# Moving operands and lower weights at other places within 256 bytes of SBUF

### What does this kernel compute?

```python
def first_block(...):            # 2 layers; x and ctx, 256 tokens each
    x   = x   + 0.5 * m2 * swiglu(modulate(rms_norm(x), ...), ffn1_w_gu, ffn1_w_down)
    ctx = ctx + 0.5 * ...                                   # the same weights
    ... attention, pooling and Fourier mixers on h @ w_in, then @ w_out
    x   = x   + 0.5 * m8 * swiglu(..., ffn2_w_gu, ffn2_w_down)
    # ctx takes no part after the mixers of the last layer
    return rms_norm(x) * final_gain

def second_block(x, ...):        # 4 layers; x alone
    for i in range(4):           # rglru, sgu, conv, rglru
        x = x + mixer(rmsnorm(x))
        x = x + square(relu(rmsnorm(x) @ mlp_w1[i])) @ mlp_w2[i]
    return rmsnorm(x) * final_norm_g
```

### What was edited?

Buffers can be given a place modulo 256 (`line`). Wide operands (`nh`, `nl`, `hh`, `hl`) lie at 128, narrow ones at 64: `bh`, `bl`, `oh`, `ol`, `mh`, `ml`, and new narrow names for the memory of `nh`, `nl` and `hh`, chosen by width. `whi` stays at 128. A slot of `wlo` is 64 bytes longer, of which nothing is used, so its four slots lie at 128, 192, 0 and 64. No instruction, transfer or wait is added or taken away.

```diff
+LINES = 256
+WIDE_AT = 128
+NARROW_AT = 64
...
-        def sb(name, shape, dt=F32):
+        def sb(name, shape, dt=F32, line=None):
             size = 4 * int(np.prod(shape[1:]))
             off = (place[0] + 31) // 32 * 32
+            if line is not None:
+                off += (line - off) % LINES
...
-        whi = sb("whi", [P, RING, SLOT], F32R)
-        wlo = sb("wlo", [P, RING, SLOT], F32R)
+        whi = sb("whi", [P, RING, SLOT], F32R, line=128)
+        wlo = sb("wlo", [P, RING, SLOT + 16], F32R, line=128)
+        place[0] -= 64
+        cvec = sb("cvec", [P, KD, 2])
...
-        nh = sb("nh", [P, KD, T], F32R)
-        nl = sb("nl", [P, KD, T], F32R)
+        nh = sb("nh", [P, KD, T], F32R, line=WIDE_AT)
+        lower_at = place[0]
+        nl = sb("nl", [P, KD, T], F32R, line=WIDE_AT)
...
-        hh = sb("hh", [P, NF * T], F32R)
-        hl = sb("hl", [P, NF * T], F32R)
+        hh = sb("hh", [P, NF * T], F32R, line=WIDE_AT)
+        hl = sb("hl", [P, NF * T], F32R, line=WIDE_AT)
+        place[0] = common
+        nh_s = sb("nh_s", [P, KD, T], F32R, line=NARROW_AT)
+        place[0] = lower_at
+        nl_s = sb("nl_s", [P, KD, T], F32R, line=NARROW_AT)
+        n_hi = {T: nh, S: nh_s}
+        n_lo = {T: nl, S: nl_s}
+        place[0] = mixer
+        hs_both = sb("hs_both", [P, 2 * NF * S], F32R, line=NARROW_AT)
...
-        bh = sb("bh", [P, KD, S], F32R)
+        bh = sb("bh", [P, KD, S], F32R, line=NARROW_AT)
...          # bl, oh, ol, mh, ml likewise
-                    one = mm3(dst0, at0, k, nh[:, k, 0:w], nl[:, k, 0:w], k == 0, k == KD - 1)
+                    one = mm3(dst0, at0, k, n_hi[w][:, k, 0:w], n_lo[w][:, k, 0:w], k == 0, k == KD - 1)
...          # every use of nh, nl and of narrow hh likewise
-                dve.tensor_tensor(wlo[:, r, :], raw[:, PLACE["main", at] % RING, :], whi[:, r, :].bitcast(F32),
+                dve.tensor_tensor(wlo[:, r, 0:SLOT], raw[:, PLACE["main", at] % RING, :], whi[:, r, :].bitcast(F32),
```

More of the change, by code:

```diff
@@ L226, in build @@
         common = place[0]
-        nh = sb("nh", [P, KD, T], F32R)
-        nl = sb("nl", [P, KD, T], F32R)
+        nh = sb("nh", [P, KD, T], F32R, line=WIDE_AT)
+        lower_at = place[0]
+        nl = sb("nl", [P, KD, T], F32R, line=WIDE_AT)
         csil = sb("csil", [P, KD, 32])
-        cvec = sb("cvec", [P, KD, 2])
         mod = sb("mod", [P, DEPTH * N_MOD, KD, 2])
@@ L235, in build @@
         mixer = place[0]
-        hh = sb("hh", [P, NF * T], F32R)
-        hl = sb("hl", [P, NF * T], F32R)
-        hidden_s_end = mixer + 8 * NF * S
+        hh = sb("hh", [P, NF * T], F32R, line=WIDE_AT)
[8 more added lines that the diff above has]
+        hs_both = sb("hs_both", [P, 2 * NF * S], F32R, line=NARROW_AT)
+        hidden_s_end = place[0]
         place[0] = mixer
@@ L275, in build @@
         place[0] = common
-        bh = sb("bh", [P, KD, S], F32R)
-        bl = sb("bl", [P, KD, S], F32R)
-        oh = sb("oh", [P, NR, S], F32R)
-        ol = sb("ol", [P, NR, S], F32R)
+        bh = sb("bh", [P, KD, S], F32R, line=NARROW_AT)
+        bl = sb("bl", [P, KD, S], F32R, line=NARROW_AT)
+        oh = sb("oh", [P, NR, S], F32R, line=NARROW_AT)
+        ol = sb("ol", [P, NR, S], F32R, line=NARROW_AT)
         inv_row = sb("inv_row", [P, T])
@@ L282, in build @@
         second = place[0]
-        mh = sb("mh", [P, NM * S], F32R)
-        ml = sb("ml", [P, NM * S], F32R)
+        mh = sb("mh", [P, NM * S], F32R, line=NARROW_AT)
+        ml = sb("ml", [P, NM * S], F32R, line=NARROW_AT)
         gates_at = (nc.sbuf_usable_end - 4 * 2 * len(GATE_BLOCKS) * P) // 32 * 32
@@ L584, in joint_tiles @@
                     pe.wait_ge(nl_ready, c["nl"] - KD + k + 1)
-                    one = mm3(dst0, at0, k, nh[:, k, 0:w], nl[:, k, 0:w], k == 0, k == KD - 1)
+                    one = mm3(dst0, at0, k, n_hi[w][:, k, 0:w], n_lo[w][:, k, 0:w], k == 0, k == KD - 1)
                     if k == KD - 1:
                         one.then_inc(slots_done, 1)
-                    two = mm3(dst1, at1, k, nh[:, k, 0:w], nl[:, k, 0:w], k == 0, k == KD - 1)
+                    two = mm3(dst1, at1, k, n_hi[w][:, k, 0:w], n_lo[w][:, k, 0:w], k == 0, k == KD - 1)
                 two.then_inc(slots_done, 1)
@@ L603, in up4 @@
                             dst = bank(2 * u + half, w)
-                        src_h, src_l = (bh, bl) if mlp else (nh, nl)
+                        src_h, src_l = (bh, bl) if mlp else (n_hi[w], n_lo[w])
                         out_tile(dst, at + 2 * u + half, dyn, w, src_h, src_l)
@@ L659, in group @@
                             elif n > 1:
-                                out_tile(bank(2 * (q % 2) + n % 2, w), at + n, i * 8, w, nh, nl)
+                                out_tile(bank(2 * (q % 2) + n % 2, w), at + n, i * 8, w, n_hi[w], n_lo[w])
                             if n == 3 and done:
@@ L961, in mixer1 @@
                 pe.wait_ge(o_lo, c["og"])
-                short_down(f"out{l}", w, nh, nl, OUT_K, readies)
+                short_down(f"out{l}", w, n_hi[w], n_lo[w], OUT_K, readies)
             pe.wait_ge(consts_ready, 1)
@@ L1003, in _ @@
                 else:
-                    down(f"ffn2_down{l}", NF, S, hid(hh, S, S), hid(hh, S, S, NF * S), 1)
+                    down(f"ffn2_down{l}", NF, S, hid(hs_both, S, S), hid(hs_both, S, S, NF * S), 1)
             c["block2"] = 1
@@ L1251, in unit @@
                     act.activation(tmpa[:, u % 2, 0:w], bank(2 * (u % 2), w), ACT.Silu).then_inc(up_act, 1)
-                    dst = hh
+                    dst = hh if w == T else hs_both
                 if between:
@@ L1352, in o_upper @@
                     act.wait_ge(o_done, c["op"] + 2 * g + 2)
-                    act.activation(nh[:, t, s * S:(s + 1) * S], bank(4 + g % 2, S), ACT.Copy).then_inc(o_hi, 1)
+                    act.activation(n_hi[w][:, t, s * S:(s + 1) * S], bank(4 + g % 2, S), ACT.Copy).then_inc(o_hi, 1)
                 def exponent(u):
@@ L1373, in attention @@
                     act.wait_ge(side_done, 4 * l + m + 1)
-                    act.activation(nh[:, 4 + m, 0:w], bank(pool_at + m, w), ACT.Identity,
+                    act.activation(n_hi[w][:, 4 + m, 0:w], bank(pool_at + m, w), ACT.Identity,
                                    scale=vcol("pool_scale", 2 * l + m)).then_inc(side_hi, 1)
@@ L1377, in attention @@
                     act.wait_ge(side_done, 4 * l + m + 3)
-                    act.activation(nh[:, 6 + m, 0:w], bank(fft_at + m, w), ACT.Copy).then_inc(side_hi, 1)
+                    act.activation(n_hi[w][:, 6 + m, 0:w], bank(fft_at + m, w), ACT.Copy).then_inc(side_hi, 1)
                 turned(0)
@@ L1459, in _ @@
                 w = mix_w(l)
-                norm(w, MOD(l, 6), nh)
+                norm(w, MOD(l, 6), n_hi[w])
                 ffn_up(f"ffn2_up{l}", w, GROUPS.get(f"ffn2_up{l}", 0))
@@ L1696, in lower @@
                         last = dve.scalar_tensor_tensor(
-                            out=nl[:, m, part], in0=tmpb[:, m % 2, part], scalar=mod[:, ord_shift, m, s:s + 1],
-                            in1=nh[:, m, part].bitcast(F32), op0=ALU.add, op1=ALU.subtract)
+                            out=n_lo[w][:, m, part], in0=tmpb[:, m % 2, part], scalar=mod[:, ord_shift, m, s:s + 1],
+                            in1=n_hi[w][:, m, part].bitcast(F32), op0=ALU.add, op1=ALU.subtract)
                     last.then_inc(nl_ready, 1)
@@ L1790, in lower @@
             def lower(u, udyn, w, mlp, local, ldyn):
-                w, h, l_ = (T, mh, ml) if mlp else (w, hh, hl if w == T else hh)
+                if mlp:
+                    w, h, l_ = T, mh, ml
+                elif w == T:
+                    h, l_ = hh, hl
+                else:
+                    h = l_ = hs_both
                 dve.wait_ge(hid_hi, udyn + (u + 1))
@@ L1924, in o_lower @@
                     dve.wait_ge(o_hi, c["og"] + g + 1)
-                    dve.tensor_tensor(nl[:, t, part], bank(4 + g % 2, S), nh[:, t, part].bitcast(F32),
+                    dve.tensor_tensor(n_lo[w][:, t, part], bank(4 + g % 2, S), n_hi[w][:, t, part].bitcast(F32),
                                       ALU.subtract).then_inc(o_lo, 1)
@@ L1959, in attention @@
                     dve.wait_ge(side_hi, 4 * l + m + 1)
-                    dve.scalar_tensor_tensor(out=nl[:, 4 + m, 0:w], in0=bank(pool_at + m, w),
+                    dve.scalar_tensor_tensor(out=n_lo[w][:, 4 + m, 0:w], in0=bank(pool_at + m, w),
                                              scalar=vcol("pool_scale", 2 * l + m),
-                                             in1=nh[:, 4 + m, 0:w].bitcast(F32), op0=ALU.mult,
+                                             in1=n_hi[w][:, 4 + m, 0:w].bitcast(F32), op0=ALU.mult,
                                              op1=ALU.subtract).then_inc(side_lo, 1)
@@ L1965, in attention @@
                     dve.wait_ge(side_hi, 4 * l + m + 3)
```

(2 more changed lines are left out.)

### Where does the old version spend its time?

The page is one execution under the profiler, slowest core; times in us unless marked ns, Lnnn a source line. Parts: engine busy times, 40 slices in busy tenths (PEclk is TensorE's granted clock), DMA queues, the critical chain, the costliest instruction groups (busy, mean ns, idle before and its releaser), DMA issues. The chain is left out here.

```text
span 2879.9 us, 45663 instructions
## 1 busy us (share of the span) xinstructions
PE 2773.6 (96%) x17738; PEld 2475.4 (86%) x17738; DVE 1794.8 (62%) x2373; ACT 1186.0 (41%) x1717; POOL 197.6 (7%) x224
## 2 busy tenths in 40 slices
PE   7999999999999999999999988999999999998998
PEld 4888877778888788887789988999899999998998
DVE  4777545677752577723755478765575677569764
ACT  3232233543221323222554455545554445455543
POOL 0000012000000000001100023002100000013000
PEclk9999999999999999999999999999999999999999
DMA  6555422135552255533245533555355556543553
GB/s 247 190 181 189 153 97 74 33 120 181 185 166 96 85 185 183 188 103 105 74 172 185 189 122 123 171 191 180 121 175 192 173 184 211 191 157 106 167 194 125
DMA packets 120371, 443.70 MB, mean 154 GB/s; under 512 B 13440, under 2 KB 14848, under 8 KB 119616
## 3 DMA queue, kind: packets, MB, share of 16 engines
q1 hardware_dynamic: 119248, 431.38, 45.7%
q0 software_dynamic: 1008, 10.75, 1.0%
HBM read 441.03 MB, written 1.05 MB: 154 GB/s over the span
## 5 line engine op out<-in xcount | busy, mean ns | idle before, releaser
L1631 DVE TENSOR_TENSOR wlo<-raw,whi 128x1024 fp32r<-128x1024 f32 x672 | 828.4, 1236 | 611.1 <-ACT whi L1161 608.4
L1161 ACT ACTIVATE whi<-raw 128x1024 fp32r<-128x1024 f32 x672 | 706.9, 1054 | 670.4 <-PE ps L521 626.3
L519 PE MATMUL ps<-nh,whi 128*128 128x512 f32 (+1 forms) x1696 | 620.0, 366 | 19.3 <-DVE nl L1696 17.3
L520 PE MATMUL ps<-nl,whi 128*128 128x512 f32 (+1 forms) x1696 | 614.2, 362 | 0.0
L521 PE MATMUL ps<-nh,wlo 128*128 128x512 f32 (+1 forms) x1696 | 613.4, 362 | 0.0
L519 PE MATMUL ps<-bh,whi 128*128 128x256 f32 x1664 | 481.9, 290 | 10.6 <-DVE bl L1718 7.5
L520 PE MATMUL ps<-bl,whi 128*128 128x256 f32 x1664 | 472.1, 284 | 0.0
L521 PE MATMUL ps<-bh,wlo 128*128 128x256 f32 x1664 | 471.8, 284 | 0.0
L519 PEld LDWEIGHTS ps<-nh,whi 128*128 128x128 f32 x1696 | 323.9, 191 | 83.6 <-issue 29.4
L521 PEld LDWEIGHTS ps<-nh,wlo 128*128 128x128 f32 x1696 | 324.0, 191 | 49.1
L520 PEld LDWEIGHTS ps<-nl,whi 128*128 128x128 f32 x1696 | 324.2, 191 | 47.3 <-issue 0.5
(11 more groups left out here) (221 smaller groups left out, 3200.7 us busy)
## 6 DMA issues: line engine op xcount, KB each, us to landing
raw<-stream SPq DMA_DIRECT2D x800, 512.0 KB, 3.4
head<-stream SPq DMA_DIRECT2D x8, 1024.0 KB, 15.2
gates_w<-gate_in POOLq DMA_DIRECT2D x2, 3328.0 KB, 12.9
cst<-cst_in POOLq DMA_DIRECT2D x2, 1280.0 KB, 5.8
X<-x_in SPq DMA_DIRECT2D x1, 2048.0 KB, 8.2
out<-X SPq DMA_DIRECT2D x8, 128.0 KB, 2.0
fftw<-fftw_in POOLq DMA_DIRECT2D x2, 256.0 KB, 5.8
ws<-ws_in POOLq DMA_DIRECT2D x1, 512.0 KB, 4.1
```

Source lines behind the costliest of these rows:

```text
L519: pe.matmul(dst, w1, rhs_hi, start=start, stop=False)
L520: pe.matmul(dst, w1, rhs_lo, start=False, stop=False)
L1161: act.activation(whi[:, at % RING, :], raw[:, n % RING, :], ACT.Copy).then_inc(w_hi_ready, 1)
L1631: dve.tensor_tensor(wlo[:, r, :], raw[:, PLACE["main", at] % RING, :], whi[:, r, :].bitcast(F32), ALU.subtract).then_inc(w_ready, 1)
```

### How fast was the old version?

| | |
|---|---|
| median of 3 runs | 2880.02 us (2879.95 to 2881.08) |
| profiled execution | 2881.92 us, span 2879.9 us |
| granted clock, mean | 0.985 |
| TensorE (PE) busy | 2773.6 us, 96%, 17,738 matmuls |
| weight loads (PEld) busy | 2475.4 us, 86% |
| VectorE (DVE) busy | 1794.8 us, 62% |
| ScalarE (ACT) busy | 1186.0 us, 41% |
| DMA | 443.70 MB, mean 154 GB/s |

### What was expected?

TensorE, busy 96% of the span, was taken to bound the kernel. 2880 less 27 us (narrow) and 3 us (wide) gave 2850 us; the prediction was 2848 us, between 2805 and 2882.

### Did it help?

New time over old: 0.998, so close to no change.

The changed kernel takes 2875.4 us (median of 11 runs, 2871.94 to 2877.05), against 2881.08 us for the kernel before (11 runs): a ratio of 0.998, 95% interval 0.9971 to 0.9989. It is faster by 5.7 us, where about 32 us were forecast.

What follows compares the result with a forecast made beforehand.

Steps and rivals of the forecast that it cites:

- narrow term: All 256-column products, some 10,400: operands moved to 64 would gain 2.6 ns each, 27 us, if 64 equals 192.
- sum: Whole kernel: 2880 us less 27 for narrow and 3 for wide products, 2850 us; lower weights counted as nothing.
- only the distance between starts can move the time: TensorE stretches without a gap: the change alters only where operands lie, so it acts only through start-to-start distance.
- the treatment of the lower weights: Lower weights at four places: touch a third of all products, direction unknown, nothing in the sum, range widened downward.
- The 3 us expected from wide hh at 128: Wide hh products, some 1,600: moving from 192 (229 ns) to 128 would gain 2 ns each, 3 us.
- The feared case: Narrow operands: 64 worse than 128 by 2.6 ns against weights at 128, giving 2907 us; slower was given 0.09.

### Why was the prediction right in its narrow term, in part by chance, and wrong in its sum?

The main cause of the small gain is the second half of the change, the uneven slots of the lower weights. With them alone undone the kernel takes 2848.7 us, 33 us less than before; with them in place it takes 2875.4 us. They cost about 27 us, most of what the moved operands gain.

- That TensorE bounds the kernel and only the distance between starts can move the time was right for the main effect. In stretches at full clock and without a gap, mh went from 120.2 to 117.0 ns with no instruction or transfer changed.
- That narrow operands at 64 would be as good as narrow hh was at 192, about 2.6 ns less and 27 us in all, came out in size: all narrow starts went from 119.8 to 117.1 ns, 10,900 x 2.7 = 29 us. The agreement is in part chance, since two effects are in it. With the uneven slots and the narrow operands still at 128, hh at 192, the narrow products already went at 118.5 ns. With even slots at 128 the move to 64 gave 115.5 ns, 4.3 ns less, and with all slots at 0 113.7. That 64 would be as good as 192 was an assumption; no run has all narrow operands at 192 with the weights left at 128.
- **The step that failed** is the treatment of the lower weights: the prediction noted that they touch a third of all products, found no row that told the direction, entered nothing for them and widened the range downward only. They made the wide products slower, nh included, which had kept its place: 227.4 to 230.0 ns over all wide starts, 5,230 x 2.6 = 14 us. The same slots with every moving operand in its old place gave 230.1 ns. They also took from the narrow products at 64: 117.1 ns with them, 115.5 without, 10,900 x 1.6 = 17 us.
- A third of all products was too few as well. With all lower weights at 0, two of each three wide matmuls were slow: the one that uses them, 234 ns from its start to the next, and the one beside which they are loaded, 232 ns; the remaining one stayed at 227.
- The 3 us expected from wide hh at 128 did not come for the same reason: hh went from 228.8 to 230.5 ns. With the lower weights all at 128 it went at 227.0 ns, as expected.
- The feared case, that 64 is a worse place than 128 for narrow operands (2907 us), did not occur in any kernel.
- Two smaller costs were in no term. In the two traces TensorE is at half of its clock for 96.4 us instead of 85.9, and its idle time grew from 106.3 to 108.4 us. Over the timed runs the mean granted clock was 0.982 after and 0.984 before (medians), up to 6 us of a 2875 us span; single runs of the kernel before lie between 0.980 and 0.986, so this is no more than a tendency. It can't be the cause: the kernel with the lower weights all at 128 spent more time at half clock (119.3 us) and was still 33 us faster than before.

The Trainium skill, page "TensorE: Matmul & The Clock Gate", section "Back-to-back issue gap", gives N / 2.4 + 2.5 ns between isolated matmuls at full clock; worked out from that, an estimate, it is 109.2 ns for 256 columns and 215.8 for 512. The best paces here, 113.3 ns for narrow and 226.7 ns for wide products, each with a weight load of its own, lie 4 and 11 ns above it, and the place of the operands moves them by up to 7 and 4 ns.

What stays open is why a distance is good or bad, and why the best one differs between 256 and 512 columns. The runs show the pace for a few distances, not the circuit behind it. That places repeat after 256 bytes is an assumption of the layout; the runs compare places within it.

### What carries over to other kernels?

When TensorE has no gap, compare the distance between starts of equal matmuls whose operands lie at different places: a difference of 2 to 3 ns that nothing else explains is worth counting, as at 16,000 matmuls it is 30 to 50 us. Moving operand and weights are a pair, so try them together and by width. Here the lower weights at 0 gave the fastest narrow products (113.7 ns) and slow wide ones (230.9); at 128 they gave fast wide ones (226.7) and narrow ones at two paces (115.5 in the mean). No run used 128 in the wide part and 0 in the narrow part of one kernel. A part of a change that touches many products and whose direction no row shows widens the range to both sides, and should be a change of its own.

### What was not expected of the hardware?

- The pace of a matmul stream depends on how weights and moving operand lie to each other: with places that differ by 64 to 192 bytes, narrow products went from 113.3 to 120.0 ns, all at full clock, without waits and with the same instructions. A shift of the whole layout by 64 bytes left the time (2880.9 us) and every pace as they were.
- The same addresses can have two paces. With narrow operands at 64 and all weights at 128, the mh products of three MLPs went at 117.8 ns and those of the fourth at 113.3 (60.28 / 532 = 113.3 ns in its window, 60.28 / 512 = 117.7 in the second MLP's). What picks one is not settled.
- The traces of the two kernels with even lower weights (all at 128, all at 0; both 2848.7 us) have more time at half clock, 119.3 and 104.4 us, than that of the kernel before, 85.9 us. That a faster pace brings this is not shown: the kernel with the uneven slots alone has 105.7 us, and the one shifted as a whole 94.3.
